# Splitting own tokens 80 to a core, with one selection for all rows, in an eight-core streaming encoder layer

### What is the reference?

```python
x = x + 0.5 * swiglu(rmsnorm(x, ffn1_norm), ffn1_w_gate, ffn1_w_up, ffn1_w_down)
z = rmsnorm(x, mix_norm) @ w_in
gb, gc, xv, q, k, v, qi, ki, wi = jnp.split(z, SPLIT_POINTS, axis=-1)
conv_out = gb * causal_conv3(gc * xv)
# sparse attention: each token attends to its top keys by an indexer
dots = einsum('bthd,bsd->bths', qi, ki) * 64 ** -0.5      # 8 indexer heads
score = einsum('bths,bth->bts', relu(dots), wi)           # own chunk and before
_, sel = top_k(score, n_sel)                              # 128 prompt, 68 stream
attn = softmax(q . k[sel]) @ v[sel]
x = x + concat(conv_out, attn) @ w_out
x = x + 0.5 * swiglu(rmsnorm(x, ffn2_norm), ffn2_w_gate, ffn2_w_up, ffn2_w_down)
```

### Which lines change?

Own tokens are 80 to a core: in cores 0 to 3, 48 of the prompt and two streams (32), in cores 4 to 7, 80 of the prompt. OUT becomes 80, OWN 82. A pair tile is now 16 tokens by 8 heads, so five prompt tiles (PT = 5) and two stream tiles (TILES = 7) replace four and two; every core runs all seven, and a table (`live`, `w_scale`) sets to zero those that it has no tokens for. All 80 rows pass 16 rounds of the selection; a stream row, which needs 68 keys, is given 60 entries in the table of inadmissible keys that are taken in the rounds too. There is one mask. The logits of streams and prompt wait for it together, prompt and stream values add up in one PSUM bank, and one copy brings them out. What handled streams apart (the transfer of the pads, two small ACT copies, halves of POOL and DVE operations) goes or is joined. In FFN2 only the number of columns changes.

```diff
-OWN = T - AT_S
-OUT = CHUNK + NS
+OUT = (SEQ + NB * NT) // CORES
+FIXED = OUT - NS
+OWN = OUT + 2
+AT = T - OWN
-ROUNDS_S, ROUNDS_P = (TOPK_S + PAD) // 8, TOPK_P // 8
+ROUNDS = TOPK_P // 8
+PAIRS = 4 * OUT
+PT = PAIRS // HD
+TILES = PT + SAMPLES
...
             sp.wait_ge(used, ALL_PIECES)
             load_ring(6)
-            sp.dma_start(score[0:OUT, T:T + PAD], pads).then_inc(tables_in, 16)
...
-            for n in range(1 + SAMPLES):
+            for n in range(TILES):
                 for r in range(2):
-                    mm = pe.matmul(ps[HD * r:HD * (r + 1), 3, 4 * n:4 * n + 4], wi_cols[:, HD * n:HD * (n + 1)],
+                    mm = pe.matmul(ps[HD * r:HD * (r + 1), 3, n:n + 1], w, key_row[0:8, r:r + 1], start=True, stop=True)
...
-            for j, bank in enumerate((6, 7, 4, 1)):
-                pe.matmul(ps[:, bank, :], qi_p[:, j, :], kit, start=True, stop=True).then_inc(dot_done, 1)
+            for n in range(PT):
+                pe.matmul(ps[:, DOT_BANKS[n], :], qi_b[:, n, :], kit, start=True, stop=True).then_inc(dot_done, 1)
...
-            for _ in range(ROUNDS_S):
-                top_round(OUT, T + PAD)
-            mask_of(slice(CHUNK, OUT)).then_inc(mask_s_ready, 1)
-            for n in range(ROUNDS_S, ROUNDS_P):
-                top_round(CHUNK, T)
-            mask_of(slice(0, CHUNK)).then_inc(mask_p_ready, 1)
+            for _ in range(ROUNDS):
+                link(dve.max(top8[0:OUT, :], score[0:OUT, :]))
+                link(dve.match_replace(score[0:OUT, :], top8[0:OUT, :], score[0:OUT, :], TAKEN))
+            dve.scalar_tensor_tensor(out=mask[0:OUT, :], in0=score[0:OUT, :], scalar=STILL, in1=off[0:OUT, :],
+                                     op0=ALU.is_gt, op1=ALU.max).then_inc(mask_ready, 1)
...
-            pe.wait_ge(mask_s_ready, 1)
-            pe.wait_ge(q_ready, 4)
+            pe.wait_ge(mask_ready, 1)
+            pe.wait_ge(q_ready, 2)
             pe.wait_ge(kt_ready, 1)
...
-            for g, bank in enumerate((6, 5, 1, 7)):
-                pe.matmul(ps[:, bank, :], bft[0:CHUNK, 0, :], mask[0:CHUNK, :], start=True, stop=False)
-                pe.matmul(ps[:, bank, :], q_p[:, g, :], kt[:, :], start=False, stop=True).then_inc(logits_done, 1)
+            for n, bank in enumerate(P_BANKS):
+                pe.matmul(ps[:, bank, :], bft[0:OUT, n, :], mask[0:OUT, :], start=True, stop=False)
+                pe.matmul(ps[:, bank, :], q_b[:, n, :], kt[:, :], start=False, stop=True).then_inc(logits_done, 1)
...
+            for r in range(2):
+                half = slice(HD * r, HD * (r + 1))
+                for k in range(4):
+                    pe.matmul(ps[half, 0, 0:PAIRS], v_tok[:, k, half], pt_prompt[:, :, k, half],
+                              start=(k == 0), stop=False, skip_group_check=True)
...
             for r in range(2):
                 half = slice(HD * r, HD * (r + 1))
-                pool.tensor_tensor(q_p[half, :, half], tiles4(qw)[half, :, 2 + NS:OWN],
-                                   tiles4(qrot)[half, :, 2 + NS:OWN], ALU.add).then_inc(q_ready, 1)
-                pool.tensor_tensor(q_s[half, :, half].rearrange("p b (j t) -> p b j t", j=4), streams(tiles4(qw)[half]),
-                                   streams(tiles4(qrot)[half]), ALU.add).then_inc(q_ready, 1)
+                pool.tensor_tensor(q_b[half, :, half].rearrange("p n (g t) -> p n g t", g=4),
+                                   by_tile(tiles4(qw)[half, :, 2:OWN]), by_tile(tiles4(qrot)[half, :, 2:OWN]),
+                                   ALU.add).then_inc(q_ready, 1)
```

More of the change, by code:

```diff
@@ L1102, in _ @@
             copy(folds_r[:, :], folds)
-            for n in range(4 + SAMPLES):
+            for n in range(TILES):
                 act.wait_ge(relu_done, n + 1)
@@ L1432, in _ @@
                                           op0=ALU.mult, op1=ALU.add))
-            def top_round(rows, width):
-                link(dve.max(top8[0:rows, :], score[0:rows, 0:width]))
-                link(dve.match_replace(score[0:rows, 0:width], top8[0:rows, :], score[0:rows, 0:width], TAKEN))
-            def mask_of(rows):
-                return dve.scalar_tensor_tensor(out=mask[rows, :], in0=score[rows, 0:T], scalar=STILL, in1=off[rows, :],
-                                                op0=ALU.is_gt, op1=ALU.max)
@@ L1466, in _ @@
+            for i, (n, bank) in enumerate(zip(SOFT_ORDER, S_BANKS + P_BANKS)):
+                dve.wait_ge(logits_done, i + 1)
+                dve.tensor_reduce(low[:, n:n + 1], ps[:, bank, 0:T if n < PT else SD], AX.X, ALU.max, negate=True)\
+                    .then_inc(low_ready, 1)
+                if i == SAMPLES:
                     for b in range(SAMPLES):
-                        weigh(exp_s_ready, b, p_sample(b), sum_s, inv_s, p_s_ready)
-                else:
-                    weigh(exp_p_ready, g - 1, p_prompt(g - 1), sum_p, inv_p, p_p_ready)
@@ L1555, in _ @@
             norm_factors(1)
-            for blocks in (qi_p, qi_s, q_p, q_s):
+            for blocks in (qi_b, q_b):
                 pool.memset(blocks[:, :, :], 0.0).then_inc(set_up, 1)
@@ L1678, in core_tables @@
-    bf = np.zeros((P, 3, P), np.float32)
-    bf[:CHUNK, 0] = p[:CHUNK, None] == p[None, :] % CHUNK
-    for b in range(SAMPLES):
-        bf[CHUNK:OUT, 1 + b] = p[:NS, None] == NT * b + p[None, :] % NT
+    folds = (p[:, None] % NT + OUT - NT == np.arange(OUT - NT + OUT)[None, :]).astype(np.float32)
+    live = np.ones((P, TILES), np.float32)
+    live[:, PT:] = streams
+    live[:, PT - SAMPLES:PT] = not streams
+    rows = np.arange(P)[:, None]
+    tab = np.concatenate([rot, head, cos, sin, folds, live * np.float32(8.0 ** -0.5 * HD ** -0.5), live,
+                          rows % 4 == np.arange(4), rows // 4 == np.arange(2), np.full((P, 1), not streams)],
+                         axis=1).astype(np.float32)
@@ L1682, in core_tables @@
+    bf = np.stack([p[:, None] == NT * n + p[None, :] % NT for n in range(PT)], axis=1).astype(np.float32)
     off = np.zeros((P, T), np.float32)
-    off[:CHUNK] = col < 0
+    own = col[T - OUT:]
+    limit = np.where(own >= 0, (own // CHUNK + 1) * CHUNK, 0)
+    off[:OUT] = (col < 0)[None, :] | (col[None, :] >= limit[:, None])
     own_tile = np.arange(T - P, T)
-    for b in range(SAMPLES):
-        mine = (own_tile >= AT_S + NT * b) & (own_tile < AT_S + NT * (b + 1))
-        rows = slice(CHUNK + NT * b, CHUNK + NT * (b + 1))
+    for b in range(SAMPLES if streams else 0):
+        mine = (own_tile >= T - NS + NT * b) & (own_tile < T - NS + NT * (b + 1))
+        rows = slice(FIXED + NT * b, FIXED + NT * (b + 1))
+        off[rows, :PAST] = 0.0
@@ L1688, in core_tables @@
         off[rows, PAST:SD] = ~mine
         off[rows, SD:] = 1.0
[L1690 removed]
+        off[rows, SD:SD + PADS] = -1.0 - np.arange(PADS) / 128.0
     to_bf = mybir.dt.np(BF16)
[L1692 removed]
+    return {"tables": tab, "bf_tables": (bf * OFF).astype(to_bf), "inadm": off.astype(to_bf)}
 def lay_out(i):
```

345 lines of the change are left out of this document (156 added, 189 removed).

### Where does the old version spend its time?

How to read it: one execution, slowest core, us unless ns; L and a number is a source line. 1 busy time by engine, 2 the same in 40 slices (tenths; PEclk the granted TensorE clock), 3 DMA queues, 4 the chain that set the end, 5 groups by cost and what they waited for, 6 DMA issues and landing times.

```text
span 575.4 us, 13196 instructions; the slowest of 8 cores (565.9 to 575.4 us)
## 1 busy us (share of the span) xinstructions
PE 562.7 (98%) x5558; PEld 512.1 (89%) x5558; DVE 381.7 (66%) x694; ACT 213.8 (37%) x431; POOL 44.5 (8%) x60
## 2 busy tenths in 40 slices
PE   6999999999999999999999997999999999999998
PEld 5888899999999999999999986878798699999998
DVE  3859997978787987878787976693699522222200
ACT  4924644454354454445345442532221510000000
POOL 0010000000000000000000000252055610000000
PEclk8899999999999999999999998899999998888899
DMA  7612442333333232233333036904299999999800
GB/s 219 216 56 68 147 150 77 101 112 109 110 110 111 75 107 82 74 106 110 110 110 111 3 108 206 318 3 149 87 311 343 330 327 334 334 343 334 293 17 16
DMA packets 19835, 91.03 MB, mean 158 GB/s; under 512 B 3008, under 2 KB 3904, under 8 KB 13760
## 3 DMA queue, kind: packets, MB, share of 16 engines
q1 hardware_dynamic: 19488, 90.10, 48.3%
q10 hardware_dynamic: 288, 0.09, 0.1%
HBM read 89.44 MB, written 0.73 MB: 157 GB/s over the span
## 4 chain that ended last, share of the span: by engine, by line
PE 89%; DVE 5%; issue 1%; POOL 1%; DMA 1%; ACT 1%; SPq 0%; POOLq 0%; DVEq 0%; ACTq 0%
PE ps L910 18%; PE ps L642 11%; PE ps L644 11%; PE ps L643 11%; PE ps L583 9%; PE ps L584 9%; PE ps L585 9%; PE ps L680 5%; PE ps L845 2%; DMA x<-xt 1%; DVE wl L1191 1%; POOL sqacc L1543 1%; PE ps L864 1%; DVE xl L1195 1%; PE ps L793 1%
## 5 line engine op out<-in xcount | busy, mean ns | idle before, releaser
L642 PE MATMUL ps<-xt_h,wh 128*128 128x256 f32 x288 | 82.7, 287 | 0.6 <-ACT snap L962 0.6
L644 PE MATMUL ps<-xt_h,wl 128*128 128x256 f32 x288 | 82.7, 287 | 0.0
L643 PE MATMUL ps<-xt_l,wh 128*128 128x256 f32 x288 | 82.7, 287 | 0.0
L583 PE MATMUL ps<-hid,wh 128*128 128x512 f32 x176 | 71.3, 405 | 3.2 <-DVE x L1318 3.2
L584 PE MATMUL ps<-hid,wh 128*128 128x512 f32 x176 | 71.1, 404 | 0.0
L585 PE MATMUL ps<-hid,wl 128*128 128x512 f32 x176 | 70.5, 401 | 0.0
L910 PE MATMUL ps<-hn,ring 128*64 128x96 f32 x1408 | 70.2, 273 | 0.0
L910 PEld LDWEIGHTS ps<-hn,ring 128*64 128x64 f32 x1408 | 69.6, 157 | 0.1
L642 PE MATMUL ps<-xh,wh 128*128 128x256 f32 x216 | 63.2, 293 | 0.7 <-DVE wl L1191 0.7
L644 PE MATMUL ps<-xh,wl 128*128 128x256 f32 x216 | 63.1, 292 | 0.0
L643 PE MATMUL ps<-xl,wh 128*128 128x256 f32 x216 | 63.1, 292 | 0.0
(11 more groups left out here) (230 smaller groups left out, 974.6 us busy)
## 6 DMA issues: line engine op xcount, KB each, us to landing
raw<-gu SPq DMA_DIRECT2D x44, 512.0 KB, 4.1
ring<-gu SPq DMA_DIRECT2D x22, 1024.0 KB, 9.6
raw_dn<-dn SPq DMA_DIRECT2D x22, 512.0 KB, 4.8
ring<-dn SPq DMA_DIRECT2D x11, 1024.0 KB, 7.8
ring<-win SPq DMA_DIRECT2D x10, 1024.0 KB, 13.8
ring<-wout SPq DMA_DIRECT2D x4, 1024.0 KB, 20.0
x<-xt SPq DMA_DIRECT2D x4, 512.0 KB, 10.3
raw<-wkk SPq DMA_DIRECT2D x2, 512.0 KB, 7.2
```

The source lines that it names most:

```text
L583: pe.matmul(out, ah, bh, start=first, stop=False)
L642: pe.matmul(out, ah, bh, start=fresh, stop=False, skip_group_check=True)
L643: pe.matmul(out, ah, bl, start=False, stop=False, skip_group_check=True)
L644: mm = pe.matmul(out, al, bh, start=False, stop=last, skip_group_check=True)
```

### What were the times without the change?

| | us |
|---|---|
| median of 3 runs | 576.96 (576.46 to 581.47) |
| profiled execution | 577.3 |
| its slowest core (core 6), span | 575.4 |
| its fastest core (core 1), span | 565.9 |

### What did the forecast say?

PE was taken to bound the kernel, with late code behind the weight transfers stalling gate and up. Terms -0.4 + 0.5 + 3.1 - 4.8 = -1.6 on 577.3 gave 575.7, less 0.34 for the median: 575.4 us, range 565 to 582.

### Faster or slower?

Run time went down by 1.0%.

The changed kernel took 572.0 us (median) where the kernel before took 576.96; the ratio is 0.9896 (95% interval 0.9856 to 0.9937). A second comparison on another occasion gave 0.9861 (0.9792 to 0.993), 571.21 against 577.79 us. So it is 1.0 to 1.4% faster, some 6 us.

The account below looks back on a forecast made before the run.

Parts of the forecast that it names:

- Gate and up, "I take 6.85 ... +3.1": FFN2's gate and up: late code makes most pieces take 6.85 us, stage 73.7 us, +3.1, bounds -2.8 to +6.4.
- core 3's 6.94 us: Gate and up before the change: period of a piece of code in core 3, where PE stops for late code.
- The lead of two clean pieces: Gate and up: the first two pieces of code still run from a lead, 5.7 us each.
- code comes at the pace of the weights: Rival for gate and up: the period of a piece settles at 6.2 us; -9.0, 568.0 us in all; chance 0.20.
- Gate and up at the clock 0.81 as the bound before: Gate and up in core 6 before: PE busy throughout at clock 0.81, 70.6 us for 1408 instructions.
- Down, "-4.8": FFN2's down stage: 31.47 us falls with the columns to 26.2, -5.2, taken as -4.8 for a lower clock.
- The selection and the logits, "-0.4": Mixer up to the start of the logits: bounds -1.5 to +2.0 us, taken as -0.4.
- the bound from below: Start of the logits: PE comes early and waits for the one mask, ready at 445.4 us; -1.5 at best.
- Logits to FFN2, "+0.5": Stretch from logits to FFN2: added logits, transposes and prompt values against saved projection columns, sum +0.5 us.
- one more prompt tile, +1.37: Logits: one more prompt tile costs 0.32 + 1.05 = +1.37 us.
- Code is hidden: Rival: core 3's idle time has another cause, gate and up gains -11.8; 559.0 us in all; chance 0.10.
- Slower, from the first piece on: Rival: code stalls from gate and up's first piece, period 6.94 us, +6.4 there; 581.5 us in all; chance 0.12.

Follow-up runs that it names:

- the kernel before, again: The kernel before without any edit, profiled a second time; 580.94 us in a single execution.
- few bytes: Only a sixteenth of each FFN2 weight unit loaded: 551.91 us in the changed kernel, 559.25 us in the kernel before.
- four by columns: The changed kernel with each 1 MB ring unit brought by four 256 KB transfers split by columns; 581.36 us, ratio 1.0041 to the kernel before.
- the mixed run: The changed kernel with every fourth pair of gate and up matmuls as one matmul of 128 weight columns; 578.47 us, ratio 1.0006 to the kernel before.

### Why was the prediction right or wrong?

The forecast, 575.4 us and 0.3% faster with a range of 565 to 582, holds the measured 572.0; most of its chance (0.62) lay within 1%, and by the ratio the result is just beyond, on the side that had 0.32. PE does stop at the end of each piece for code that is late behind the weights, as the working had it; the sizes were missed in these steps. That gate and up came out near its old length rests on the one profile of the kernel before that the working used: beside the other the stage gained 4.3 us.

- **Gate and up, "I take 6.85 ... +3.1": the term that was mis-sized.** As a mean of the cores the stage went from 70.9 to 71.3 us, +0.4, and a piece takes 71.3/11.1 = 6.4 us. The step carried core 3's 6.94 us, from one core, over to all as what a late piece costs. The runs show a round of 6.3 us in the changed kernel (4.0 + 0.9 + 1.4), and of 6.8 (4.5 + 0.9 + 1.4) in the kernel before, again, and in its run with FFN2 on 80 columns; so the columns alone do not make the difference, and what does is open. The lead of two clean pieces was not there either: all eight cores stopped at the first end of a piece already, and at 9 to 11 of their 11. The stage lies between the rival "code comes at the pace of the weights" (11.4 + 9.1 x 6.2 = 67.8 us) and the forecast (73.7).
- **Gate and up at the clock 0.81 as the bound before.** For core 6 in that execution this stands: its pieces landed 1.5 to 3.0 us ahead of their use, where a stop ends 1.0 to 1.6 us behind a landing, so code was close to late and PE's own 70.6 us set the length. It is not a property of the kernel: run again, it stops at 127 matmuls in all cores, and with few bytes it needs 59.4 at the clock 1.00. Why PE's work at 0.81 filled just the length that the transfers take is open.
- **Down, "-4.8".** 32.5 to 27.3, -5.2. In the first execution of the changed kernel, with the clock near 0.81 in most cores, 32.5 to 29.6. The lower clock that the working allowed for comes and goes, in cores with and without streams.
- **The selection and the logits, "-0.4".** QI to dots -0.7 (worked out -0.4), dots to scores 9.3 to 10.5, +1.2 (worked out +1.26), scores to mask 26.6 to 25.7, -0.9 (worked out -0.71). Then code: in core 7 PE stood 1.07 us in its own tiles, until 1.5 us after a piece had landed, and began the logits 0.95 us after the mask.

DVE's timeline of core 7, then PE's, changed kernel:

```profile
444.46 0.83 DVE L1434 SCALAR_TENSOR_TENSOR mask<-score,off 80x512 bf16<-80x512 f32 x1
```

```profile
444.52 1.79 PE L693 MATMUL ps<-hn,ring 128*64 128x82 f32 x44 [1.07 <-issue]
446.24 0.34 PE L871 MATMUL ps<-mask,bft 80*128 80x384 bf16 x1
...
447.88 0.38 PE L877 MATMUL ps<-mask,bft 80*128 80x512 bf16 x1
448.10 1.02 PE L878 MATMUL ps<-kt,q_b 128*128 128x512 f32 x2
448.96 0.38 PE L877 MATMUL ps<-mask,bft 80*128 80x512 bf16 x1
...
460.54 1.86 PE L904 MATMUL ps<-pt_prompt,v_tok 128*64 128x320 f32 x8 [0.49 <-ACT pt_prompt L979]
```

With few bytes PE came early and waited for the one mask, as the bound from below had it (core 6; 1.45 us idle, released by DVE):

```profile
442.06 0.34 PE L872 MATMUL ps<-mask,bft 80*128 80x384 bf16 x1 [1.45 <-DVE mask L1435]
```

- **Logits to FFN2, "+0.5".** 24.1 to 23.6 us, -0.5. The term "one more prompt tile, +1.37" failed: a tile now starts every 448.96 - 447.88 = 1.08 us where it was 1.37, so five tiles cost 5.4 us and four cost 5.5. PE has a small new wait of 0.49 us for ACT ahead of the prompt values.
- **The rivals.** "Code is hidden" falls with the few-bytes run: where the transfers are gone, so is the idle time, in both kernels. The Trainium skill ("Runtime: NRT & Kernel Launch", Instruction fetch mechanics) calls the crossing from one block of code to the next "mostly hidden"; the runs agree at a DMA share of 0.11 (no idle time over 1408 instructions) and disagree at 0.99 (15.9 us). "Slower, from the first piece on" had the stops from the first piece right, but needed a mean period above 6.8 us; it was 6.4.

What stays open: by what path a full DMA delays the start of a piece by some 4 us. The Trainium skill ("DMA: Bandwidth & Descriptors", Queues, rings and completion order, on arbitration) has each DMA engine take turns between its queues a whole packet at a time, which would put a piece of code behind weight packets. In these runs rows of 2 KB in place of 8 KB (four by columns) left the delay at 4.2 us for 4.0, so the length of a row alone does not set it; nor does the DMA's busy share alone, as with two transfers under way, at 0.89 to 0.95, it was 4.4.

### What carries over to other kernels?

Where a stage streams its weights with the DMA full, work out bytes over the highest rate first, as a floor, even if PE looks busy throughout: here PE's work at the clock 0.81 had just that length, and cutting columns turned into idle time. Length times the measured rate proves nothing in a ring, where a unit is issued for each that is used. Look for "issue" stops at a constant count of instructions in every core, not only the slowest, and in more than one profile, and see in narrow windows of the DMA whether a piece of code lands just ahead of each stop's end. Moving transfers out of such a stage pays only if the stage that takes them has room.

### What did the runs show of the hardware that was not expected?

- The next piece of PE's code is asked for at about the crossing into the present one: it starts at that crossing with the DMA at 0.11, and 4.0 us behind it with the DMA at 0.99 (medians).
- Changing the shape of the weights between matmuls costs 0.12 to 0.16 us each time (the mixed run). The logits agree: with mask rows of 64 partitions a tile took 0.32 + 1.05 us, with 80 it takes 1.08 in all. The Trainium skill ("TensorEngine Tiling (Array Packing)", Key Properties) says that changing the tiling mode drains the engine; the 0.29 us a tile is what a change to and back would give, which for the logits is an inference from these two numbers.
- The clock followed neither the columns nor the gaps alone: without transfers, 96 columns ran gate and up at 1.00 (59.4 us), 80 columns at 0.88 to 0.90 (55.0 us, where 59.4 x 80/96 would be 49.5), with PE busy without a gap in both. With transfers and also without a gap, 96 columns had 0.81 to 0.82 (six cores before); with some 16 us of idle time, 80 columns had 0.91 to 1.00. What set it, these runs don't show.
- With at most two transfers under way the DMA moved 302 GB/s, for 334 with some 2.6.
